# Hybrid attention layer on eight cores: later turns of the second sequence's x, one projection moved a tile on, and a tail that adds up in the logits' banks

**Trace summary.** How to read it: one execution, slowest core, us unless ns; L and a number is a source line. 1 busy time by engine, 2 the same in 40 slices (tenths; PEclk the granted TensorE clock), 3 DMA queues, 4 the chain that set the end, 5 groups by cost and what they waited for, 6 DMA issues and landing times.

```text
span 2948.7 us, 76596 instructions; the slowest of 8 cores (2924.8 to 2948.7 us)
## 1 busy us (share of the span) xinstructions
PE 2747.2 (93%) x30160; PEld 1715.0 (58%) x30160; DVE 1207.0 (41%) x2416; ACT 2257.0 (77%) x2435; POOL 285.2 (10%) x336
## 2 busy tenths in 40 slices
PE   6889999999999999999999999998999999999995
PEld 1555665555555666566665666665666655565552
DVE  0324444445353444534445442454122443242445
ACT  1578888888888888887877788776877788878881
POOL 3100010000110001210011110102000000020001
PEclk9999999999999999999999999999999999999998
DMA  9985353233544333433353333436232221141223
GB/s 235 199 155 131 112 106 105 84 83 103 109 109 112 94 94 79 134 129 99 118 157 124 117 103 128 131 125 166 81 119 62 96 72 68 56 167 60 75 74 109
DMA packets 178308, 330.47 MB, mean 112 GB/s; under 512 B 108836, under 2 KB 134820, under 8 KB 155816
## 3 DMA queue, kind: packets, MB, share of 16 engines
q1 hardware_dynamic: 135848, 286.76, 30.0%
q0 software_dynamic: 42112, 38.81, 9.9%
HBM read 284.63 MB, written 79.70 MB: 124 GB/s over the span
## 4 chain that ended last, share of the span: by engine, by line
PE 72%; ACT 8%; issue 7%; DMA 7%; DVE 4%; SPq 1%; POOL 0%; ACTq 0%; DVEq 0%; POOLq 0%
PE ps_psB L1160 28%; PE ps_psA L1123 16%; PE ps_psC L1191 9%; PE ps_psC L1200 6%; PE ps_psC L1220 5%; ACT sb_PT L1264 5%; PE ps_psC L734 4%; DMA sb_XC<-xp 2%; ACT sb_PT L1262 2%; DMA xsb<-xs 1%; DMA sb_WX<-w_in 1%; DMA sb_WA<-w_ada 1%; PE ps_psB L1146 1%; DMA utp<-sb_WA 1%; PE ps_psC L1207 1%
## 5 line engine op out<-in xcount | busy, mean ns | idle before, releaser
L1262 ACT ACTIVATE sb_PT<-ps_psA 128x1024 bf16<-128x1024 f32 x832 | 851.8, 1024 | 371.9 <-PE ps_psA L1123 365.0
L1160 PE MATMUL ps_psB<-sb_VA,sb_PT 128*128 128x129 bf16 x16384 | 1113.2, 221 | 4.5 <-DVE sb_PT L1392 2.2
L1160 PEld LDWEIGHTS ps_psB<-sb_VA,sb_PT 128*128 128x128 bf16 x16384 | 941.4, 98 | 289.5 <-issue 274.8
L1264 ACT ACTIVATE sb_PT<-ps_psA 128x1024 bf16<-128x1024 f32 x832 | 849.0, 1020 | 0.0
L1123 PE MATMUL ps_psA<-sb_QT,sb_KT 64*128 64x512 bf16 x4096 | 687.8, 383 | 54.5 <-ACT sb_PT L1264 42.6
L1123 PEld LDWEIGHTS ps_psA<-sb_QT,sb_KT 64*128 64x128 bf16 x4096 | 205.3, 93 | 483.9 <-issue 429.3
L1200 PE MATMUL ps_psC<-sb_UR,sb_WX 128*128 128x512 bf16 (+1 forms) x880 | 234.1, 380 | 15.1 <-DMA sb_WX<-w_in 9.0
L1220 PE MATMUL ps_psC<-sb_WX,sb_OTL 128*128 128x512 bf16 x768 | 196.2, 382 | 18.2 <-DVE sb_ZA L1355 8.8
L1191 PE MATMUL ps_psC<-sb_UR,sb_Wqg 128*128 128x512 bf16 x752 | 194.7, 383 | 8.6 <-DVE sb_SGa L1338 6.2
L1191 PE MATMUL ps_psC<-sb_UR,sb_Wkv 128*128 128x512 bf16 x704 | 181.2, 381 | 22.4 <-DVE sb_GT L1338 11.2
L1262 ACT ACTIVATE sb_PT<-ps_psA,sb_cdiff 128x1024 bf16<-128x1024 f32 x128 | 142.6, 1114 | 73.4 <-PE ps_psA L1123 72.8
(11 more groups left out here) (132 smaller groups left out, 2158.7 us busy)
## 6 DMA issues: line engine op xcount, KB each, us to landing
sb_UR<-uts SPq DMA_DIRECT2D x89, 1024.0 KB, 4.9
sb_UR<-utp SPq DMA_DIRECT2D x47, 1024.0 KB, 6.0
xsb<-xs POOLq DMA_DIRECT2D x16, 1024.0 KB, 10.0
uts<-sb_XBF SPq DMA_DIRECT2D x16, 1024.0 KB, 9.2
sb_ZA<-xp SPq DMA_DIRECT2D x32, 512.0 KB, 6.1
yp<-sb_ZA SPq DMA_DIRECT2D x32, 512.0 KB, 3.0
sb_WA<-w_ada SPq DMA_DIRECT2D x8, 1536.0 KB, 17.2
ot<-sb_OS SPq DMA_DIRECT2D x96, 128.0 KB, 2.0
```

Source lines behind the costliest of these rows:

```text
L1160: ins = pe.matmul(out=psB[:, o:o + 129], lhsT=PT[n % 2][:, c0:c0 + 128], rhs=VA[:, pos * 130:pos * 130 + 129], start=(st.first and x == 0 ...
L1262: act.activation(out=PT[n % 2][:, 0:1024], in_=psA[:, 0:1024], func=AF.Exp, bias=bias).then_inc(S['xa'], 1)
L1264: act.activation(out=PT[n % 2][:, 1024:2048], in_=psA[:, 1024:2048], func=AF.Exp, bias=bias).then_inc(S['xb'], 1)
```

**Old kernel.**

| what | before |
|---|---|
| time of the kernel, median of three | 2947.81 us |
| the profiled execution's own time, and its span on the slowest core (5) | 2950.22 us, 2948.7 us |
| spans of the eight cores | 2924.8 to 2948.7 us |
| TensorE, ScalarE, VectorE, GpSimd busy | 93%, 77%, 41%, 10% |
| DMA share in the slices of the first 220 us | 9, 9, 8 tenths (73.7 us each) |
| mean granted clock of TensorE, core 5 | 0.987 |
| granted clock, 140 to 150 us / 200 to 210 / 210 to 220 / 2900 to 2910 / 2910 to 2920 | 0.73 / 0.64 / 0.85 / 0.50 / 0.51 |
| one main step with four projection matmuls in it, from the chain at 217 to 226 us | 2.42 us |

**Task.**

```python
u = x * (1.0 + scale[:, None]) + shift[:, None]
qa, ka, va, ga, qb, kb, vb, gb = jnp.split(u @ w_in, SPLIT_OFFSETS, axis=-1)
oa = window_gqa(qa, ka, va, sink, rel_bias) * silu(ga)        # window of 128, 8 heads of 64
ob = diff_attention(qb, kb, vb, ...) * silu(gb)               # full length, 4 heads of 2 x 64
# per head: (softmax(q1 k1 / 8 + bias) - lam * softmax(q2 k2 / 8 + bias)) @ v, then rms_norm
h = jnp.concatenate([oa, ob], axis=-1) @ w_out
y = layer_norm(ALPHA * x + gate[:, None] * h, ln_g, ln_b)
```

**Patch.** The set-up keeps chunks 1, 2, 0 in its first three buffers in that order. The second head's keys and values of chunk 0 are projected in tile 1, right before the window queries of the same chunk, and no longer in tile 0, so the two use one loaded chunk. The first three chunks of the second sequence are cast, turned and modulated under keys 8, 6 and 4 steps later. In the tail the last tile's `OTL` is read with seven parts as soon as the buffer is free; the first four half rows are projected over seven eighths into `psA`'s four banks ahead of the last transpose; VectorE writes the gated last part directly into `OTL`, and the last eighth is added to each.

```diff
-FIRST = (1, 0, 2)
+FIRST = (1, 2, 0)
...
-                if T == 0:
+                if T == 1:
                     units += kv(0, 1, 0)
-                elif T % 3 == 0:
+                if T and T % 3 == 0:
                     units += kva(0, T // 3)
...
-                else:
+                elif T:
                     units += ga(0, T // 3)
...
-        filler[P.n + 9 + 2 * k] = [(u, 0, 8)]
+        filler[P.n + 9 + 2 * k] = [(u, 7, 8)] if 1 <= k <= 4 else [(u, 0, 8)]
+    for k, u in enumerate(tail[1:5]):
+        filler[P.n + 1 + k] = [(u, 0, 7)]
...
     for c, s0 in enumerate(P.turns):
+        s0 += (8, 6, 4)[c] if c < 3 else 0
         pool(s0 - 8, 'xcast', c)
         sp(s0 + 4, 'xturn', c)
         for dc in range(8):
             T.turn_at[s0 + 8 + dc] = (c, dc)
         sp(s0 + 17, 'uts', c)
...
-                        sp.dma_start(out=dap(OTL, 0, [[4096, 128], [512, 8], [1, 512]]),
-                                     in_=dap(ot_d, o.tile * 8 * 128 * 512, [[512, 128], [128 * 512, 8], [1, 512]])).then_inc(S['otl'], 16)
+                        parts = len(o.parts)
+                        sp.dma_start(out=dap(OTL, 0, [[4096, 128], [512, parts], [1, 512]]),
+                                     in_=dap(ot_d, o.tile * 8 * 128 * 512, [[512, 128], [128 * 512, parts], [1, 512]])).then_inc(S['otl'], 16)
...
+                out = psC[:]
+                if kd == 'R' and u.tail is not None:
+                    out = psA[:, u.tail % 4 * 512:u.tail % 4 * 512 + 512]
+                    W.wait_ge('xb', N)
+                    W.wait_ge('fe', u.idx - 3 if u.tail >= 4 else 0)
+                    W.wait_ge('fe', T.last_ot.idx + 1 if hi == 8 else 0)
+                elif lo == 0:
+                    W.wait_ge('fe', u.idx)
...
-                    W.wait_ge('os%d' % (u.os % 3), 16 * (u.os // 3))
+                    if u.tail is None:
+                        out = OS[u.os % 3][:]
+                        W.wait_ge('os%d' % (u.os % 3), 16 * (u.os // 3))
+                    else:
+                        out = OTL[:, 7 * 512:8 * 512]
+                        W.wait_ge('fl', T.tiles[-2].end.idx + 1)
...
-                    dve.scalar_tensor_tensor(out=half, in0=half, scalar=ALPHA, in1=psC[:], op0=ALU.mult, op1=ALU.add).then_inc(S['fe'], 1)
+                    add = psC[:] if u.tail is None else psA[:, u.tail % 4 * 512:u.tail % 4 * 512 + 512]
+                    dve.scalar_tensor_tensor(out=half, in0=half, scalar=ALPHA, in1=add, op0=ALU.mult, op1=ALU.add).then_inc(S['fe'], 1)
```

More of the change, by code:

```diff
@@ L59, in __init__ @@
         self.late = 0
+        self.tail = None
         self.idx = self.done = None
@@ L226, in segment_lists @@
             segs.append((ph, p, h, t, local, units))
-    tail = [Unit('OT', parts=1, p=1, h=3, c=3)] + row(1, 4)
+    tail = [Unit('OT', parts=1, p=1, h=3, c=3, tail=0)] + row(1, 4)
+    for k, u in enumerate(tail[1:]):
+        u.tail = k
     return segs, tail
@@ L258, in make_plan @@
     for k, u in enumerate(tail):
-        filler[P.n + 9 + 2 * k] = [(u, 0, 8)]
+        filler[P.n + 9 + 2 * k] = [(u, 7, 8)] if 1 <= k <= 4 else [(u, 0, 8)]
+    for k, u in enumerate(tail[1:5]):
+        filler[P.n + 1 + k] = [(u, 0, 7)]
     for k, pieces in enumerate(filler):
         for u, lo, hi in pieces:
-            if lo == 0:
+            if hi == 8:
                 u.idx = len(P.units)
                 P.units.append(u)
-            if hi == 8:
                 u.done = k
@@ L445, in make_tables @@
         if u.kind in ('OT', 'WT'):
-            u.os = len(T.os)
-            T.os.append(u)
+            if u.tail is None:
+                u.os = len(T.os)
+                T.os.append(u)
+            else:
+                T.last_ot = u
             u.fc = 4 + u.h if u.kind == 'OT' else u.i
@@ L467, in make_tables @@
             o.tile, o.first, o.parts = a.tile, a, [u for u in T.os if u.tile == a.tile]
-            assert len(o.parts) == 8
+            assert len(o.parts) == (8 if a.tail is None else 7)
             T.tiles.append(o)
@@ L1168, in piece @@
                 half = range(lo, hi)
+                out = psC[:]
[6 more added lines that the diff above has]
+                    W.wait_ge('fe', u.idx)
                 if lo == 0:
-                    W.wait_ge('fe', u.idx)
                     if u.visit is not None:
@@ L1219, in piece @@
                     for fc in half:
-                        ins = pe.matmul(out=psC[:], lhsT=OTL[:, fc * 512 + u.q * 128:fc * 512 + (u.q + 1) * 128],
+                        ins = pe.matmul(out=out, lhsT=OTL[:, fc * 512 + u.q * 128:fc * 512 + (u.q + 1) * 128],
                                         rhs=WX[:, fc * 1024 + u.n * 512:fc * 1024 + (u.n + 1) * 512], start=(fc == 0), stop=(fc == 7))
@@ L1348, in evacuate @@
                     gate = GT[u.gi % 3][:] if kd == 'OT' else SGa[:, u.i * 512:(u.i + 1) * 512]
-                    dve.scalar_tensor_tensor(out=OS[u.os % 3][:], in0=psC_b[:, 0:512], scalar=scalar, in1=gate,
+                    dve.scalar_tensor_tensor(out=out, in0=psC_b[:, 0:512], scalar=scalar, in1=gate,
                                              op0=ALU.mult, op1=ALU.mult).then_inc(S['fe'], 1)
```

**Outcome.** New time over old: 0.9946, so faster.

| | time, us | ratio to the kernel before, 95% interval |
|---|---|---|
| before, nine executions, median | 2948.27 | |
| after, nine executions, median | 2932.25 | 0.9946 [0.9935, 0.9958] |
| after, the profiled execution and its span on the slowest core (6) | 2929.38, 2927.8 | |

The change saves 16 us, 0.54%. The forecast was 2925 us, a gain of 22.5 by its sum. (Executions in which one die ran at a lower clock are left out of every ratio and of the means over cores; a median of all executions contains them.)

A forecast was written before the change was run, and what follows sets the result against it. Where the change acts, waits in two places and TensorE between them were taken to bound the kernel; 2947.8 less 12 us at the start and 10.5 in the tail gave 2925 us, range 2914 to 2939.

The forecast's parts named there:

- The tail: Last stage: store, reading back and first eight matmuls leave the chain; about 10.5 us gained.
- the seven parts: Tail: readable from 2894.0 us, landing near 2900, their 28 matmuls ending near 2907, when the last transpose is due.
- The first addition: Tail, VectorE: comes about 9.5 us earlier, and the rest 1 us closer.
- The start: First tiles: shorter waits less what is given back, a gain of about 12 us.
- The wait for the first turned chunk: Near 200 us: VectorE asks for the chunk 19 us later, covering TensorE's 10.8 us stand; fallen clocks about 2 us with both stalls.
- The closer turns: Between chunks: seven steps, 17 us, against 18.4 us for store and turn; 2 us given back for short waits.
- The projection moved from tile 0 to tile 1: Tile 1 has ten projections, tile 0 too few to fill TensorE behind ScalarE; 2 to 3 us given back.
- The wait for the weights: Early, TensorE stands 6.0 us for the second head's weights; first key projection two steps later covers some 4 us.
- The way to a slower kernel: Three closer turns each arrive as late as the first, 17.0 us, stopping VectorE some 10 us each; 2960 us.

**Why the prediction was right, and where it was not.**

**The outcome.** The change made the kernel faster by 16 us, 0.54% (0.9946 [0.9935, 0.9958]), and the measured 2932.25 us lies inside the range of 2914 to 2939 around 2925. The main cause is the tail: with the tail's part of the change alone the kernel took 2934.33 us beside 2940.77 (0.9971 [0.9960, 0.9982]), and the mean over the cores fell by 10.3 us (2932.6 to 2922.3), beside 15.2 for the full change on another chip (2931.4 to 2916.2). The other 5 us come from the start. Below, tile 0 is the stretch of the step list from the first product of attention to VectorE's first copy of the tile's accumulators, and tiles 1 and 2 to 4 are the stretches behind it, each as the mean of eight cores.

**The tail, said to be worth about 10.5 us: right in its size.** The stage after the last product fell from 54.9 to 43.9 us in the mean. The step that the seven parts are read from the moment the buffer is free, and that their 28 matmuls are done when the last transpose is due, was 2 us too early: read and products took 14.9 us, not 13, and the transpose waited about 2.5 us for them. The first addition came 8.5 us earlier, not 9.5, and the additions after it closed up by 2.0 us, not 1. The two misses cancel, and that the sum still came out at 10.5 us on the slowest cores is luck.

**The start, said to be worth about 12 us: right in its direction, too large by a factor of about two.** It brought 5 us by the mean spans above; up to the end of tile 4 the profiled executions before and after differ by 7.0 us in the mean. Three steps of that sum have to be told apart.

*The wait for the first turned chunk (a chunk of the second sequence's x, cast by GpSimd's queue and read transposed by SyncE's), priced at 10.8 us and 1 us for the clock.* It went as foretold, on every core. But 10.8 us was TensorE's wait on core 5, the slowest and the one that waited longest; cores 0 to 4 had 5.6 to 7.7 us, cores 6 and 7 none. With the later turns added to the tail's change, tile 1 lost 6.2 us in the mean (46.6 to 40.4), not 11 or 12. This is the largest error. The time is that of the slowest of eight cores that do not wait for each other, and with core 5 cured another sets it: the slowest profiled core is now core 6, which had no such wait before (2937.3 us then, 2927.8 now). Nor is the slowest core a fixed one: in 19 executions of the kernel before on the second chip it was one of seven cores. Why the first turn took 17.0 us on core 5 was not tried, but the trace of the kernel before points at a cast as well: on cores 0 to 5 GpSimd issued the next chunk's cast between 0.7 us before the turn and 4.5 us after it, and the turn took 15.4 to 19.0 us; on cores 6 and 7 the cast came 4.9 and 5.3 us after it, and the turn took 6.8 and 9.4 us. With the tail alone one core had the cast 4.9 us after the turn and still 16.9 us, so this cause is not shown.

*The closer turns, priced at 2 us given back.* After the turned chunk has been modulated it is stored, and only then is the next one turned into the same buffer; the later turns left seven steps for both. With the later turns and nothing else new at the start, tiles 2 to 4 grew by 5.4 us (135.5 to 140.9); in the full change by 4.0. The forecast had the place right and the arithmetic close (17 us between two chunks, 18.4 for a store and a turn) but not the load: it had noted that GpSimd's queue would issue its casts as before, and did not ask what they would now meet. The cast of the third chunk follows the end of tile 1, while the store of the first chunk, chunk 0, had moved eight steps on, onto it. On core 5 the store took 15.7 us where it had taken 9.8, VectorE waited 7.6 us, and TensorE's next eight matmuls took 3.57 us where eight take 1.74 us at full clock: the granted clock was 0.67 between 250 and 260 us, and this is about the rate of the lower of its two levels, 1.2 GHz in place of 2.4. With the cast held back until the second turned chunk had landed the store took 8.5 us there, 6.5 to 9.1 us on the eight cores in place of 12.3 to 16.1, and VectorE waited for none of the first three chunks (0.9 us on one core in a second measurement), with the same seven steps. So the collision is shown as the cause of the wait. That the kernel is faster without it is not: the ratio with the cast held was 0.9947, twice, beside 0.9946. The Trainium skill (DMA: Bandwidth & Descriptors, "Queues, rings and completion order") says that each DMA engine goes round between the queues that have work for it, packet by packet; by that a store from SyncE and a cast from GpSimd slow each other down, and the trace agrees, with 15.7 us against 8.5.

*The projection moved from tile 0 to tile 1, priced at a net 2 to 3 us.* It was worth more, but only with the later turns. With the projection back in place and all else kept (timed on another chip) it can be set apart: the full change starts its first product 2.5 us earlier (127.5 to 125.0), is 8.6 us shorter in tile 0, 5.8 longer in tile 1 and 1.4 shorter in tiles 2 to 4; the mean span lies 10.8 us under the kernel before without it and 15.2 us with it, each on its own chip, so it brings 4.4 us. The wait for the weights (5.6 to 8.2 us) went entirely, not "some 4 of the 6.0 us", and two effects were missed. The first step no longer carries a whole projection of eight matmuls, which ran at the low clock. And in tile 1 TensorE now stops once, 1.5 to 3.8 us long on each of the eight profiled cores, with no releaser in the profile; no such stop stands in a kernel whose projection stayed in tile 0. The Trainium skill (TensorE: Matmul & The Clock Gate, "Part 1: The HAM clock gate") says that the throttled state is the default and activity releases it; the trace agrees, with 3.60 us for those eight matmuls (0.45 us each) after two idle stretches of over 2 us, against 0.22 us each later on.

**The parts don't add.** Alone, the later turns save 0.5 us of the mean span. Without them the moved projection ends tile 1 2.8 us later than the tail alone does (219.4 against 216.6 us from the start of the span), because the first chunk lands when its cast and turn are done, whatever TensorE has done meanwhile. Together they gain about 5 us: the projection makes tile 0 short, and the later turns keep VectorE from standing at the chunk that the short tile reaches too early.

**The way to a slower kernel,** that the closer turns would all come as late as the first did, at 17 us, and stop VectorE some 10 us each, happened in a mild form for one of them: VectorE waited 1.3 to 7.6 us for it on the eight cores of the profiled execution, and 0.4 us for the next one on two. The 2960 us named for it does not follow from the forecast's own terms: three waits of 10 us and the tail's gain make 2967 us, or 2957 with the first wait of 10.8 us gone.

**What to carry to other kernels.**

Before a wait is priced into the time of a kernel whose cores run apart, read it on every core: the slowest core's wait is the largest of eight draws, and the gain is nearer to the mean. When a transfer is moved, lay the whole new timetable of transfers beside it, those that did not move too: this change pushed a store onto a cast that is tied to another event. Work of the tail that needs only what is long finished can be taken out of the last chain, and its gain can be read off the chain: forecast 10.5 us, measured 10.3 us in the mean span.

**What the runs showed of the hardware that was not expected.**

The first eight projection matmuls of the step list ran at a low clock although TensorE had finished a busy set-up only microseconds before. The timelines of TensorE on core 5, before:

```profile
122.06 0.61 PE L1123 MATMUL ps_psA<-sb_QT,sb_KT 64*128 64x512 bf16 x4 [2.21 <-PEq L948]
125.09 0.61 PE L1123 MATMUL ps_psA<-sb_QT,sb_KT 64*128 64x512 bf16 x2 [2.42 <-ACT sb_PT L1262]
...
126.64 3.60 PE L1191 MATMUL ps_psC<-sb_UR,sb_Wqg 128*128 128x512 bf16 x8
```

and after:

```profile
127.91 1.04 PE L1208 MATMUL ps_psC<-sb_UR,sb_Wqg 128*128 128x512 bf16 x2
```

Two idle stretches of 2.2 and 2.4 us lie before them, and the granted clock is 0.71 between 120 and 130 us. At 3.60 us for eight, a matmul took 0.45 us there against 0.22 at full clock, so a unit that stands first behind such a gap costs about twice its usual time. Moving work out of that step brought the first product forward: with the projection in tile 0 it starts at 127.1 and 127.5 us in the mean of two kernels on one chip, with the projection in tile 1 at 125.2 and 124.5 us on the same chip.

In tile 1 TensorE stopped in the middle of a run of matmuls with no releaser in the profile. The chain of core 7 after the change has 3.75 us of it, within sixteen value matmuls:

```profile
188.23 0.50 PE ps_psC L743 x9
188.73 3.75 issue
192.49 0.93 PE ps_psC L743 x7
```

Cores 0 to 6 had one such stop each, of 1.5 to 3.7 us, between 182 and 196 us. Other kernels with the projection in tile 1 have stops of over 1 us between 177 and 196 us on four, seven, six and six of their eight cores. The three kernels with the projection in tile 0 (the kernel before, the tail alone, the projection not moved) have none of over 0.9 us between 130 and 700 us. So the stops came with the moved projection; what they are stays open.
